# High and low rows of the residual kept in their own column order, and a gather that reads every eighth column as stationary

**Profiler page.** How to read it: one execution, slowest core, us unless ns; L and a number is a source line. 1 busy time by engine, 2 the same in 40 slices (tenths; PEclk the granted TensorE clock), 3 DMA queues, 4 the chain that set the end, 5 groups by cost and what they waited for, 6 DMA issues and landing times.

```text
span 1329.5 us, 16993 instructions
## 1 busy us (share of the span) xinstructions
PE 1245.7 (94%) x7202; PEld 685.9 (52%) x7202; DVE 375.4 (28%) x589; ACT 291.0 (22%) x428; POOL 7.4 (1%) x24
## 2 busy tenths in 40 slices
PE   6999999999999999999999999999989999999896
PEld 5999999999853333333333333333333333333332
DVE  4445666676541111111111111111111111111111
ACT  4445555655431101101011010101101010101101
POOL 0000000100000000000000000000000000000000
PEclk9999999999999999999999999999999999999998
DMA  9654444476648999999999999999999999999994
GB/s 327 202 185 142 159 159 149 145 262 221 280 183 340 430 428 427 426 428 428 428 428 429 428 428 429 428 428 429 428 428 429 428 428 429 428 428 429 428 428 170
DMA packets 86395, 467.41 MB, mean 352 GB/s; under 512 B 5612, under 2 KB 59060, under 8 KB 61780
## 3 DMA queue, kind: packets, MB, share of 16 engines
q1 hardware_dynamic: 85892, 465.66, 85.8%
q0 software_dynamic: 320, 0.66, 0.2%
q10 hardware_dynamic: 144, 0.52, 0.1%
HBM read 465.78 MB, written 1.05 MB: 351 GB/s over the span
## 4 chain that ended last, share of the span: by engine, by line
PE 56%; DMA 37%; DVE 4%; issue 2%; ACT 1%; SPq 0%; DVEq 0%
PE ps L739 25%; PE ps L497 22%; DMA ring<-in_w_exp_up 16%; DMA ring<-in_w_exp_gate 15%; DMA slot<-in_w_exp_up 3%; DMA slot<-in_w_exp_gate 3%; PE ps L708 2%; PE ps L642 1%; PE ps L783 1%; DVE gates L1376 1%; DVE xg L1363 1%; PE ps L576 1%; ACT gates L1032 1%; PE ps L517 1%; PE ps L536 1%
## 5 line engine op out<-in xcount | busy, mean ns | idle before, releaser
L739 PE MATMUL ps<-ring,xg 128*64 128x512 f32 x1536 | 347.8, 597 | 23.1 <-DMA ring<-in_w_exp_gate 18.1
L739 PEld LDWEIGHTS ps<-ring,xg 128*64 128x64 f32 x1536 | 103.3, 136 | 236.4 <-issue 182.5
L497 PE MATMUL ps<-xT_hi,cut 128*128 128x256 f32 x1024 | 186.2, 282 | 4.1 <-DVE xT_lo L1097 4.1
L739 PE MATMUL ps<-ring,gates 128*64 128x512 f32 x768 | 171.5, 595 | 11.0 <-ACT gates L1032 11.0
L497 PEld LDWEIGHTS ps<-xT_hi,cut 128*128 128x128 f32 x1024 | 158.7, 190 | 5.6 <-ACT cut L869 4.5
L1105 DVE TENSOR_TENSOR cut<-ring,cut 128x1024 fp32r<-128x1024 f32 x108 | 127.3, 1222 | 100.4 <-ACT cut L869 100.3
L1281 DVE TENSOR_SCALAR bias_of<-const 128x128 fp32r<-128x128 f32 x33 | 9.4, 286 | 475.3 <-PE ps L739 475.3
L497 PE MATMUL ps<-xT_lo,cut 128*128 128x256 f32 x512 | 128.1, 282 | 0.0
L869 ACT CAST cut<-ring 128x1024 fp32r<-128x1024 f32 x108 | 107.8, 1048 | 58.0 <-PE ps L497 57.1
L739 PEld LDWEIGHTS ps<-ring,gates 128*64 128x64 f32 x768 | 53.2, 137 | 112.4 <-issue 95.7
L497 PEld LDWEIGHTS ps<-xT_lo,cut 128*128 128x128 f32 x512 | 97.4, 190 | 0.0
(11 more groups left out here) (222 smaller groups left out, 1138.8 us busy)
## 6 DMA issues: line engine op xcount, KB each, us to landing
ring<-in_w_exp_gate SPq DMA_DIRECT2D x48, 2048.0 KB, 33.0
ring<-in_w_exp_up SPq DMA_DIRECT2D x48, 2048.0 KB, 35.4
ring<-in_w_exp_down SPq DMA_DIRECT2D x48, 2048.0 KB, 34.5
ring<-in_w_in SPq DMA_DIRECT2D x30, 1024.0 KB, 5.1
qk<-in_w_exp_gate SPq DMA_DIRECT2D x8, 2048.0 KB, 31.7
slot<-in_w_exp_gate SPq DMA_DIRECT2D x8, 2048.0 KB, 34.3
qk<-in_w_exp_up SPq DMA_DIRECT2D x8, 2048.0 KB, 35.3
slot<-in_w_exp_up SPq DMA_DIRECT2D x8, 2048.0 KB, 35.4
```

What stands on the lines that cost most here:

```text
L497: last = nc.tensor.matmul(bank(b, j * T, T), s_, m_, start=(c == 0 and wp + xp == 0), stop=(c == DC - 1 and wp == 1))
L739: last = nc.tensor.matmul(bank(b)[half * SLOTS:(half + 1) * SLOTS, :], w0(part, j), rows(s)[:, j, half * 512:(half + 1) * 512], start=(row ...
```

**Old kernel.**

| what | before |
|---|---|
| median of three runs | 1331.6 us |
| the profiled execution's own time | 1331.27 us |
| its span | 1329.5 us |
| PE busy (matmul) | 1245.7 us, 94% |
| PEld busy (weight load) | 685.9 us, 52% |
| DVE busy, ACT busy | 375.4 us, 291.0 us |
| DMA in 900 to 1100 us | share 1.01 of 16 engines, 429 GB/s |
| DMA in 370 to 380 us | 0 GB/s |
| PE clock granted in 390 to 395, 395 to 400, 400 to 405 us | 0.88, 0.50, 0.94 |
| PE clock granted from 405 us on | 1.00 |
| L1105, contiguous subtraction 128x1024, DVE | 1222 ns |
| L1017, `nh_hi` of tile 0, ACT, reads 32 bytes apart | 2159 ns |
| L869, contiguous cast 128x1024, ACT | 1048 ns |

**Computes.**

```python
h = h + moe_ffn(rms_norm(h, norm_moe), ...)

def moe_ffn(u, ...):                                  # u: 256 x 1024
    top_logit, top_idx = lax.top_k(u @ router_w + router_b, 4)   # of 32 experts
    ...
    xb = u_pad[row_tok]                               # the rows of u that chose expert e
    gate = jnp.minimum(xblk @ w_eg[e] + b_eg[e], 7.0)
    lin = jnp.clip(xblk @ w_eu[e] + b_eu[e], -7.0, 7.0)
    hdn = gate * jax.nn.sigmoid(1.702 * gate) * (lin + 1.0)
    ... hdn @ w_ed[e] + b_ed[e]                       # 1024 x 1024 each, float32
```

**Modification.** The two tiles are written in the column order of `h`, with contiguous reads and writes. The gather takes the columns of a chunk itself: its stationary operand is every eighth element of a row, 32 bytes apart. Moving operands, products, counts of instructions and the order of the work are the same.

```diff
 def gather(half):
     for c in range(4):
-        cs = slice((4 * half + c) * P, (4 * half + c + 1) * P)
         for tt in range(TT):
             for part in (nh_hi, nh_lo):
-                last = nc.tensor.matmul(bank(6, c * 2 * SLOTS, 2 * SLOTS), part[:, tt, cs],
+                last = nc.tensor.matmul(bank(6, c * 2 * SLOTS, 2 * SLOTS), part[:, tt, :].rearrange("t (p c) -> t c p", c=DC)[:, 4 * half + c, :],
                                         pick[:, tt, :, :], ...)
 def first_gather(half):
     ...
-                last = nc.tensor.matmul(bank(6 + half, c * 2 * SLOTS, 2 * SLOTS), part[:, tt, cs],
+                last = nc.tensor.matmul(bank(6 + half, c * 2 * SLOTS, 2 * SLOTS), part[:, tt, :].rearrange("t (p c) -> t c p", c=DC)[:, 4 * half + c, :],
                                         pick[:, tt, :, :], ...)

 # ScalarE
-nc.scalar.activation(nh_hi[:, 0, :].rearrange("t (c p) -> t c p", c=DC),
-                     h[:, 0, :].rearrange("t (p c) -> t c p", c=DC), ACT.Copy,
-                     scale=rstd[:, 0:1]).then_inc(s_nhi, 1)
+nc.scalar.activation(nh_hi[:, 0, :], h[:, 0, :], ACT.Copy, scale=rstd[:, 0:1]).then_inc(s_nhi, 1)

 # VectorE
-nc.vector.tensor_scalar(nh_hi[:, 1, :].rearrange("t (c p) -> t c p", c=DC),
-                        h[:, 1, :].rearrange("t (p c) -> t c p", c=DC), rstd[:, 1:2], None, ALU.mult)\
+nc.vector.tensor_scalar(nh_hi[:, 1, :], h[:, 1, :], rstd[:, 1:2], None, ALU.mult)\
     .then_inc(s_nhi, 1)
 def normed_low(tt):
-    nc.vector.scalar_tensor_tensor(out=nh_lo[:, tt, :].rearrange("t (c p) -> t c p", c=DC),
-                                   in0=h[:, tt, :].rearrange("t (p c) -> t c p", c=DC), scalar=rstd[:, tt:tt + 1],
-                                   in1=nh_hi[:, tt, :].bitcast(F32).rearrange("t (c p) -> t c p", c=DC),
+    nc.vector.scalar_tensor_tensor(out=nh_lo[:, tt, :], in0=h[:, tt, :], scalar=rstd[:, tt:tt + 1],
+                                   in1=nh_hi[:, tt, :].bitcast(F32),
                                    op0=ALU.mult, op1=ALU.subtract).then_inc(s_nlo, 1)
```

**Outcome.** Slower: a run takes 5.2% more time than it did.

| what | before | after |
|---|---|---|
| median of four runs | 1331.43 us | 1400.36 us (1399.62 to 1400.88) |
| ratio, 95% interval | | 1.0525 (1.051 to 1.054) |
| the profiled execution's own time, its span | 1331.27, 1329.5 us | 1400.88, 1399.1 us |
| PE busy, PEld busy | 1245.7, 685.9 us | 1347.9, 769.2 us |
| mean granted clock | 0.995 | 0.954 |

The account below looks back on a forecast made before the run. The prediction took TensorE racing the expert-weight loads as the bound: 32 x 2.1 - 39 = +28 us for the gathers and about +1 us at the start, so 1331.6 + 29 = 1360 us, range 1330 to 1372 us.

Parts of the forecast that it names:

- slack: In the expert loop: TensorE could lose 39 us over 31 gathers, about 1.26 us each or 79 ns a matmul, hidden.
- two passes: In the gather's weight loads: striding costs about 64 ns in each of two passes through the columns, 130 ns a matmul.
- TensorE then needs 29.5 us an expert: In the expert loop: with 2.1 us more a gather, TensorE goes from 27.38 to 29.5 us and never catches up.
- +28 us: Over the expert loop: 32 gathers at 2.1 us more each, less the 39 us that TensorE had to spare.
- about 1 us lost net: At the start: low rows save 1.7 us in all, the first 32 strided matmuls give back more, about +1 us net.
- this way to 1328 us: In the first expert: if strided loads cost under 79 ns a matmul, only a higher clock there could reach 1328 us.
- a still slower load: In the gather: a weight load slower at 32 bytes than at 16 would take the kernel well over 1400 us.

**Why the prediction was wrong.**

The main cause of the 69 us is the gather's strided stationary read. With the gather reading neighbouring columns and all else as in the changed kernel, it took 1326.7 us instead of 1400.4. It acts in two ways: the weight loads take longer, about 27 us, and TensorE's clock falls behind each slowed gather, about 42 us. The prediction had only the first.

**What bounds the kernel.** The prediction said that TensorE and the loads of the expert weights race, and that TensorE has about 1.26 us of slack a gather, 39 us in all. That held. With only the high rows read at a stride, each of 31 gathers was 1.0 us longer and 6 products behind them 1.7 us, 41 us together, and the kernel only 2.8 us. With both strided, no DMA was left in the chain.

**The load.** The prediction took the extra cost of a strided weight load from the nearest one in the trace (16 bytes apart, 64 ns longer than a contiguous one), doubled it because float32 loads looked like two passes, and came to 130 ns a matmul and 2.1 us a gather. Measured: 4.03 - 1.93 = 2.10 us, 131 ns a matmul. That the hardware makes two passes is still only argued. One run bears it out in part: with the gather's columns 16 bytes apart as well, its load took 329 instead of 192 ns, 137 ns more, about twice the 64. So the size was right by a reason that is not shown, and some of that is luck.

**The sum, where it failed.** The step "TensorE then needs 29.5 us an expert" took everything else in the expert to stay as it was, at full clock, and gave +28 us. An expert took 30.7 us. In the slowed gather a 128-column matmul starts every 240 ns instead of every 120. At the end of such a gather the granted clock fell to 0.50 (1.2 of 2.4 GHz); around one of them it was below 1.00 from 933.4 to 937.4 us. TensorE had no pause there in the chain. The bias product behind the gather took 0.54 instead of 0.29 us and the up product 8.09 instead of 7.04, which is 1.30 us more. With the same strided loads and 128 to 512 columns moved per matmul, the gather took as long, the clock stayed at 1.00 in the expert loop, an expert took 29.48 us and the kernel 1358.1 us. So the predicted 29.5 us an expert and 1360 us are what the change costs with the clock kept there; the clock adds 42 us.

The sum comes out with that term. Each of 31 experts takes 2.10 + 1.30 us more, 105 us; the slack hides 39 of them; and the first expert's down product ends at 430.8 instead of 426.3 us, 4.4 us later, mostly by its own slowed gather and an up product of 8.74 us. That makes about 71 us. In the trace the last down product ends at 1383.7 instead of 1314.2 us, 69.6 us later.

There was a sign of it before, though a weaker one: in the first expert of the old kernel the clock had been 0.88 and 0.50 around the first gather. But TensorE had waited there for the low rows, 0.53 us, so that row did not show that the clock can fall without a pause.

TensorE's clock was seen at two levels. The Trainium skill, page "TensorE: Matmul & The Clock Gate", section "What's actually happening", says that which one is passed depends on how busy the array has been recently. The trace agrees, and adds that an engine shown as 100% busy can fall: it was busy for 4.00 of 4.00 us where the clock was 0.57. PE's busy time counts each matmul from start to modelled end, not what the array does.

**The start.** The prediction gave 1.7 us saved in writing the low rows, and about 1 us lost net with the strided first gather. The low rows took 2 x 0.84 = 1.7 us less, and the first wide product began at 398.65 instead of 397.78 us, 0.9 us later. That held. With contiguous reads the kernel is 4.2 us faster than the one before, more than the writes alone: the first gather then runs unbroken and the clock does not fall. The prediction had named this way to 1328 us, a higher clock in the first expert. The kernel before itself spreads from 1326.3 to 1331.9 us in 18 runs; whether the clock holds in its fast ones is open.

**The range.** It ended at 1372 us. Above that the prediction had thought only of a still slower load, not of a lower clock.

**What to carry to other kernels.**

A stationary operand in float32 whose columns lie 16 or 32 bytes apart doubled the time per matmul where the weight load bounds it (120 to 240 ns here). If such an operand is read 32 times, permute it once, where it is written. Price a slowed stretch of small matmuls twice, once for itself and once for what follows at half clock, and look for the clock beside such a stretch before calling the engine busy. Work out the slack of the engine that is not the bottleneck per repetition (39 us over 31 gathers here), since cost below it is hidden and cost above it is paid: 41 us of added work cost 2.8 us here, 105 us cost 69.

**What was not expected of the hardware.**

The cost of a strided weight load is a step, not a slope: 192 ns contiguous, 196 ns at 8 bytes between columns, 329 at 16, 337 at 32. Behind it the 16 matmuls of a gather took 1.93, 2.03, 3.9 and 4.03 us. The Trainium skill, page "SBUF — State Buffer", section "Door 1: The DMA port swizzle", tells of 16-byte lines that need at least two hits each for full bandwidth. The distances agree with that: at 8 bytes a line holds two of the columns (196 ns), at 16 only one (329 ns). The same section of the Trainium skill takes a stride of four float32 as free; here that is 16 bytes, it took 329 ns, and the measurement decides.

A read 32 bytes apart is dearer for the engines that write the tiles, too: 1024 elements per partition read 32 bytes apart took ScalarE 2159 ns and 1152 contiguous, VectorE's scaling 1155 and 753, its scaled subtraction with two such inputs 2118 and 1278.

With only the high rows strided, a gather took 2.93 us and the clock fell behind 6 of the gathers in the loop, each time for a product of 8.6 to 8.7 instead of 7.04 us. The last five of them stood regularly, at every fifth expert, 143 us apart. So between "never" (contiguous reads) and "each time" (all reads strided) the same loop meets the low clock behind some gathers. Why every fifth is open.
